# Hybrid streaming layer on one core: bonus spreads and products moved between the sums of squares, gate products issued ahead of the scale spread, two GpSimd products moved to VectorE

## Chip, cores and metric

One core of one Trainium2 chip. The metric is the device time of one execution in microseconds (us); lower is better. Kernels are compared by the median of several runs.

## The reference, cut to what matters

The kernel computes one layer for 640 tokens (a prompt of 512 and 8 streams of 16) with a width of 1024: RMSNorm, one input projection, a convolution branch and an RWKV-7 branch side by side, their merge, cross attention to 256 memory tokens, SwiGLU. The change touches what stands directly ahead of the RWKV recurrence and directly behind it:

```python
w_log = -jax.nn.softplus(-(p["w0"] + jnp.tanh(wd) @ p["w_up"]).astype(f32)) - 0.5
decay = jnp.exp(-jnp.exp(w_log))
a = jax.nn.sigmoid((p["a0"] + ad @ p["a_up"]).astype(f32))
g = jax.nn.sigmoid(gd) @ p["g_up"]
kk = (kf * p["k_k"].astype(f32)).reshape(hs)
kk = kk / jnp.maximum(jnp.sqrt(jnp.sum(kk * kk, -1, keepdims=True)), 1e-12)
kf = kf * (1.0 + (a - 1.0) * p["k_a"].astype(f32))
...
y, new_wkv = _wkv7(rh, decay.reshape(hs), kh, vh, kk, a.reshape(hs), wkv_state.astype(f32))
mu = jnp.mean(y, -1, keepdims=True)
var = jnp.mean(jnp.square(y - mu), -1, keepdims=True)
y = ((y - mu) * lax.rsqrt(var + EPS_GN)).reshape(B, T, D_RWKV)
y = y * p["ln_x_g"].astype(f32) + p["ln_x_b"].astype(f32)
bonus = jnp.sum(rh * kh * p["r_k"].astype(f32), -1, keepdims=True) * vh
y = y + bonus.reshape(B, T, D_RWKV)
rwkv_out = (y.astype(xn.dtype) * g) @ p["w_o_rwkv"]
```

The sums over a head (64 channels) give 16 rows of 640 numbers, one row for each head; to multiply by them they have to be spread back over the 128 channels of a tile.

## The kernel before

Activations lie with channels on the partitions: 1024 channels are `DT` = 8 tiles of 128 x 640. The program is written by hand, one instruction stream for each engine, and semaphores order the engines; an engine runs its stream in the order of the code, and a wait holds back all that is behind it. A weight matrix is worked off in slots: a DMA into `raw`, ScalarE's rounded part `whi` (L360), GpSimd's rest `wlo` (L371), and TensorE's three products (`dense`, L393).

**The preparation of the recurrence** is a loop over the 8 tiles j. TensorE makes the two low-rank products of tile j into `ps[0]` and `ps[1]` (L1961, L1963), then spreads `rn`, the inverse norms of the heads, into `ps[2]` (L1970), then adds `p_rk` of tile j-1 to the bonus sums in `ps[3]` (`head_sum`, L1942). ScalarE's `low_rank(j+1)` (L1242 to L1245) reads `ps[0]` and `ps[1]`; its three Exp of tile j (L1270 to L1275) stand behind that in its stream. VectorE has seven instructions for a tile, each of which counts up `prep_dve`: the scan (L1576, `p_L`), `p_kk` (L1578), `p_kf` (L1581), `p_b2` (L1583, which the profile calls `p_b`), `p_rk` (L1588), `bt` (L1592, behind ScalarE's last Exp), and the `ar` of index 0 (L1595). GpSimd has two, `kt` (L1839) and the `ar` of index 1 (L1840), which count up `prep_pool`. All buffers exist twice. The recurrence begins when TensorE, VectorE and ScalarE have seen the whole of `prep_dve` and `prep_pool` and the bonus sums have been copied to `bon48` (ScalarE L1283, VectorE L1604).

**Behind the recurrence** `ar[:, j, 1, :]` holds y. Means: TensorE with `hmean` into `ps[j % 2]` (L1991), VectorE subtracts (L1610, `centred`). Squares: ScalarE (L1295) into `psq`, TensorE's `head_sum` into `ps[3]` (L1942). Then ScalarE's Sqrt (`dev16`), VectorE's reciprocal (L1612), its two halves into `rstd48` (L1615, L1617, `rl_ready`). Then the last loop over 8 tiles, here called the gate loop: TensorE spreads `rstd48` into `ps[0]` (L2003) and `bon48` into `ps[1]` (L2008) and makes the gate product g into `ps[2 + j % 2]` (L2015); VectorE scales y (L1626), multiplies v by the spread bonus (L1631, `bv`), adds both with `ln_x_b` (L1633) and multiplies by the gate (L1639, `po`); ScalarE copies `po` to `yoh` (L1300), and GpSimd makes the rest `yol` (L1850). The product with `w_o_rwkv` ("orwkv") follows when all `po` are done.

Of the kernel before, what the change touches and what calls it, by code (L numbers as in the profile page):

```python
# [15 lines left out]
ALU = mybir.AluOpType  # L16
# [10 lines left out]
HALF = NT // 2  # L27
# [49 lines left out]
def program(nc, io):  # L77
    ctx = ExitStack()
    with ctx:
# [208 lines left out]
        def by_stream(a):  # L288
# [6 lines left out]
            cn_ready ct_ready cs_ready ch_ready cl_ready stored lw_in  # L295
            rn_ready z_ready tz_ready kf_ready rnb_ready e_ready prep_dve prep_pool bonus_ready bonus_in
            pool_waits scb_made sck_made bk_made v_made nd_part nd_ready inv_step xd_in x_made sck_in bkt_in v_in t_ready t_new x_ready
            x_new rhs_ready rhs_in u_psum u_in s_ready s_sum s_new y_ready y_in mask_in
            pst_ready ps_in um_ready ns_out pr_zero states_in bonus_used ns_sum mb_ready g3_ready
            post_dve rows_zero erow_ready bonus_low rh_ready rl_ready po_ready yh_ready yl_ready mt_in merge_dve mg_ready mgh_ready mgl_ready res_in mem_in h_added mk_in mvt_in q_in mvx_ready mv_in             sp_ready mx_ready ex_ready pn_ready ptp_ready pt_in o_ready oh_ready ol_ready ost_in xm_in             kc_used vc_used ft_ready fs_ready fh_ready fhh_ready             fhl_ready y_done all_stored gup_in""".split()  # L300
# [845 lines left out]
        def _(act):  # L1146
# [89 lines left out]
            def low_rank(j):  # L1236

                s = j % 2
                act.wait_ge(S["z_ready"], j + 1)
                if j >= 2:  # L1240
                    act.wait_ge(S["prep_dve"], 7 * (j - 2) + 4)
# [9 lines left out]
            def rate_factor(j):  # L1251

                act.wait_ge(S["tz_ready"], 3 * j + 2)
                if j >= 2:
                    act.wait_ge(S["prep_dve"], 7 * (j - 2) + 5)
                    act.wait_ge(S["prep_pool"], 2 * (j - 2) + 2)
                nc.scalar.activation(p_kf[j % 2][:], p_ta[j % 2][:], ACT.Identity, scale=par[:, 16 + j:17 + j], bias=par[:, 24 + j:25 + j])\
                    .then_inc(S["kf_ready"], 1)
# [4 lines left out]
            for j in range(DT):  # L1263
                s = j % 2
                if j + 1 < DT:
                    low_rank(j + 1)
                act.wait_ge(S["prep_dve"], 7 * j + 1)
                if j >= 2:
                    act.wait_ge(S["prep_pool"], 2 * (j - 2) + 2)
                nc.scalar.activation(p_e1[s][:], p_L[s][:], ACT.Exp, scale=-DECAY / 2).then_inc(S["e_ready"], 1)  # L1270
# [136 lines left out]
        def _(dve):  # L1407
# [156 lines left out]
            for j in range(DT):  # L1564
                s = j % 2

                def made(n):
                    dve.wait_ge(S["prep_dve"], 7 * j + n)

# [16 lines left out]
                if j >= 2:  # L1586
# [193 lines left out]
        def _(pool):  # L1780
# [110 lines left out]
        def _(pe):  # L1891
# [64 lines left out]
            for j in range(DT):  # L1956
# [30 lines left out]
            for j in range(DT):  # L1987
# [4 lines left out]
                last.then_inc(S["mb_ready"], 1)  # L1992
            for j in range(DT):
                pe.wait_ge(S["square_ready"], j + 13)
                head_sum(j, psq[j % 2], S["square_summed"] if j < DT - 1 else S["var_ready"])
            pe.wait_ge(S["rl_ready"], 1)
            pe.wait_ge(S["erow_ready"], 1)
            for j in range(DT):
                cols = slice(P * j, P * j + P)
                if j:  # L2000
                    pe.wait_ge(S["post_dve"], 4 * j - 3)
                for h in range(2):
                    last = nc.tensor.matmul(cut(ps[0], h), erow48[:, cols], rstd48[:, h * HALF:(h + 1) * HALF], start=True, stop=True)  # L2003
                last.then_inc(S["g3_ready"], 1)
                if j:
                    pe.wait_ge(S["post_dve"], 4 * j - 2)
                for h in range(2):
                    last = nc.tensor.matmul(cut(ps[1], h), erow48[:, cols], bon48[:, h * HALF:(h + 1) * HALF], start=True, stop=True)  # L2008
                last.then_inc(S["g3_ready"], 1)
                if j == 1:  # L2010
# [212 lines left out]
```

## Time and profile before

| | |
|---|---|
| median of 3 runs | 1700.61 us (1696.54 to 1701.82) |
| the profiled execution's own time | 1696.31 us |
| its span, first to last instruction | 1694.6 us |
| TensorE busy (matmuls) | 1535.2 us, 91% of the span |
| VectorE busy | 844.9 us, 50% |
| GpSimd busy | 560.9 us, 33% |
| ScalarE busy | 478.2 us, 28% |

PEclk in a window is the clock granted to TensorE as a share of its full 2.4 GHz. Busy shares are means over the whole program. In the profile's slices TensorE stands at 9 tenths in most, and lower in a few; the granted clock of TensorE is lower in some of these too. The stages that the change touches are a small part of the span, and what bounds them is read in windows and in the timeline of each engine. In rows of windows the columns are the stretch, its length, the busy time and count of PE, PEld, DVE, ACT and POOL, PEclk, the share of DMA and GB/s. Times in the rows are us from the span's start; "idle before" names what ended a wait.

### The profile page before, as it was taken

What the parts mean: (1) busy time and instruction counts of PE and PEld (TensorE: products, weight loads), DVE (VectorE), ACT (ScalarE), POOL (GpSimd) and SP (SyncE); (2) the same over time, 40 slices, a digit from 0 to 9 for tenths busy, and PEclk for the clock granted to TensorE, in tenths of its full rate; (3) what the DMA queues carried; (4) which work ended last, traced back from release to release, by engine and by line L of the source; (5) the groups of instructions that cost most, each with busy time, mean ns of one, the idle gap of its engine ahead of it and who ended that gap; (6) DMA issues with size and microseconds to landing.
All of it is one profiled execution on the core that took longest, in us unless ns stands there. A gap on an engine that the chain in (4) does not pass through costs nothing.

```text
span 1694.6 us, 34717 instructions
## 1 busy us (share of the span) xinstructions
PE 1535.2 (91%) x14036; PEld 1425.6 (84%) x14036; DVE 844.9 (50%) x1172; ACT 478.2 (28%) x735; POOL 560.9 (33%) x340
## 2 busy tenths in 40 slices
PE   6999999998875899988979999869999999999995
PEld 5899999997523799974779899529999999999995
DVE  5489999704497666347426750335522112211246
ACT  4222222224551232412222342422333212211221
POOL 3655552035361000001444113005544334433441
PEclk9999999999866899987799999889999999999997
DMA  4122235223300111213131352361222222222222
GB/s 151 63 74 74 74 81 82 74 104 109 113 0 9 17 15 16 62 60 145 38 149 63 125 173 74 155 261 62 75 74 74 75 75 74 74 74 75 74 80 81
DMA packets 75847, 141.00 MB, mean 83 GB/s; under 512 B 43328, under 2 KB 46016, under 8 KB 73712
## 3 DMA queue, kind: packets, MB, share of 16 engines
q1 hardware_dynamic: 71760, 134.30, 24.8%
q0 software_dynamic: 1280, 5.24, 0.8%
q8 instruction: 67, 1.10, 0.3%
q10 hardware_dynamic: 2720, 0.20, 0.1%
q14 instruction: 20, 0.16, 0.0%
HBM read 124.76 MB, written 12.99 MB: 81 GB/s over the span
## 4 chain that ended last, share of the span: by engine, by line
PE 30%; issue 18%; POOL 9%; DVE 6%; ACT 2%; DMA 1%; SPq 1%; POOLq 0%; DVEq 0%; ACTq 0%; PEldq 0%
PE ps L393 16%; PE ps L498 9%; POOL wlo L371 7%; POOL hdl L1881 2%; PE ps L2064 1%; DMA kc<-in_kc 1%; DVE ar L1633 1%; PE ps L1991 1%; PE ps L2073 1%; PE ps L1942 1%; DVE wlo L341 1%; ACT pex L1351 0%; ACT whi L335 0%; PE ps L434 0%; DVE ht L1775 0%
## 5 line engine op out<-in xcount | busy, mean ns | idle before, releaser
L371 POOL TENSOR_TENSOR wlo<-raw,whi 128x1024 fp32r<-128x1024 f32 x149 | 375.2, 2518 | 535.5 <-ACT whi L360 535.2
L360 ACT ACTIVATE whi<-raw 128x1024 fp32r<-128x1024 f32 x158 | 166.8, 1055 | 288.4 <-PE ps L393 277.7
L393 PE MATMUL ps<-fnl,whi 128*128 128x320 f32 x704 | 160.8, 309 | 0.0
L393 PE MATMUL ps<-fnh,whi 128*128 128x320 f32 x704 | 160.4, 309 | 0.0
L393 PE MATMUL ps<-fnh,wlo 128*128 128x320 f32 x704 | 160.3, 309 | 0.0
L393 PE MATMUL ps<-xnl,whi 128*128 128x320 f32 x672 | 153.8, 310 | 2.9 <-POOL wlo L371 1.5
L393 PE MATMUL ps<-xnh,wlo 128*128 128x320 f32 x672 | 153.2, 309 | 0.0
L393 PE MATMUL ps<-xnh,whi 128*128 128x320 f32 x672 | 153.0, 309 | 0.0
L393 PEld LDWEIGHTS ps<-fnl,whi 128*128 128x128 f32 x704 | 117.7, 188 | 0.3
L393 PEld LDWEIGHTS ps<-fnh,whi 128*128 128x128 f32 x704 | 117.8, 188 | 0.0
L393 PEld LDWEIGHTS ps<-fnh,wlo 128*128 128x128 f32 x704 | 117.7, 188 | 0.0
L1477 DVE SCALAR_TENSOR_TENSOR acc<-up,vec,acc 128x512 f32<-128x512 f32 x240 | 116.2, 552 | 0.0
L393 PEld LDWEIGHTS ps<-xnl,whi 128*128 128x128 f32 x672 | 112.4, 188 | 3.8 <-POOL wlo L371 1.8
L393 PEld LDWEIGHTS ps<-xnh,wlo 128*128 128x128 f32 x672 | 112.3, 188 | 0.0
L393 PEld LDWEIGHTS ps<-xnh,whi 128*128 128x128 f32 x672 | 112.3, 188 | 0.0
L1672 DVE TENSOR_TENSOR ht<-ht,ps 128x640 f32 x40 | 32.9, 822 | 142.5 <-PE ps L393 142.5
L393 PE MATMUL ps<-hdl,whi 128*128 128x320 f32 x352 | 80.4, 309 | 1.2 <-POOL hdl L1881 1.2
L393 PE MATMUL ps<-hdh,wlo 128*128 128x320 f32 x352 | 80.2, 309 | 0.0
L393 PE MATMUL ps<-hdh,whi 128*128 128x320 f32 x352 | 80.1, 309 | 0.0
L1759 DVE TENSOR_TENSOR fgt<-ps,rstdc 128x640 f32<-128x640 f32 x22 | 18.1, 825 | 113.2 <-PE ps L393 113.0
L1843 POOL MEMSET erows<- 48x1024 f32 x1 | 0.9, 945 | 211.6 <-PE ps L498 211.6
L1765 DVE SCALAR_TENSOR_TENSOR fut<-ps,rstdc 128x640 f32<-128x640 f32 x22 | 18.1, 825 | 99.2 <-PE ps L393 99.2
(334 smaller groups left out, 3331.7 us busy)
## 6 DMA issues: line engine op xcount, KB each, us to landing
raw<-in_slots SPq DMA_DIRECT2D x174, 512.0 KB, 3.3
kc<-in_kc SPq DMA_DIRECT2D x4, 2048.0 KB, 8.9
vc<-in_vc SPq DMA_DIRECT2D x8, 1024.0 KB, 8.4
xin<-in_x SPq DMA_DIRECT2D x4, 640.0 KB, 7.8
tmp_g<-tmp POOLq DMA_DIRECT2D x8, 320.0 KB, 2.5
tmp_m<-pr POOLq DMA_DIRECT2D x8, 320.0 KB, 3.6
m1t<-tmp_m SPq DMA_DIRECT2D x1, 2560.0 KB, 12.7
t2t<-tmp_g SPq DMA_DIRECT2D x1, 2560.0 KB, 18.6
```

The costliest lines, as they stand in the source:

```text
L341: nc.vector.tensor_tensor(wlo[m % 2][:].rearrange("p a b -> p (a b)"), raw4[(m - MK) % 4][:], whi[m % 2][:].rearrange("p a b -> p (a b)"). ...
L360: nc.scalar.activation(whi[s][:].rearrange("p a b -> p (a b)"), raw[s][:], ACT.Copy).then_inc(S["w_hi"], 1)
L371: on.tensor_tensor(wlo[s][:].rearrange("p a b -> p (a b)"), raw[s][:], whi[s][:].rearrange("p a b -> p (a b)").bitcast(F32), ALU.subtract) ...
L393: last = nc.tensor.matmul(cut(ps[s], h, n), a[:, k, :], b[:, k, h * w:(h + 1) * w], start=(k == 0 and q == 0), stop=(k == k_tiles - 1 and ...
L498: last = nc.tensor.matmul(out[h], lhsT[h], rhs[h], start=start, stop=stop)
L1477: return nc.vector.scalar_tensor_tensor(out=dst, in0=src, scalar=v1("w_dw", tap + TAPS * j), in1=dst, op0=ALU.mult, op1=ALU.add)
L1633: nc.vector.scalar_tensor_tensor(out=y, in0=y, scalar=v1("ln_x_b", j), in1=bv[:], op0=ALU.add, op1=ALU.add)\
L1672: nc.vector.tensor_tensor(tile_of(ht, 2 * i + s), tile_of(ht, 2 * i + s), span(ps[s]), ALU.add)\
L1759: nc.vector.tensor_tensor(fgt[:], span(ps[0]), rstd3[:], ALU.mult).then_inc(psum_free[0], 1)
L1765: nc.vector.scalar_tensor_tensor(out=fut[:], in0=span(ps[1]), scalar=0.5, in1=rstd3[:], op0=ALU.mult, op1=ALU.mult)\
L1881: nc.gpsimd.tensor_tensor(tile_of(hdl, i), fhd[:], tile_of(hdh, i).bitcast(F32), ALU.subtract).then_inc(S["fhl_ready"], 1)
L1942: last = nc.tensor.matmul(cut(ps[3], h)[0:16, :], const("head_sum")[:, 16 * j:16 * j + 16], src[:, h * HALF:(h + 1) * HALF], start=(j == 0 ...
```

## The change

Three edits. In the preparation, the two products of GpSimd move to the end of VectorE's seven instructions, so that `prep_dve` counts 9 for a tile and `prep_pool` is gone. Between the sums of squares, TensorE spreads the bonus of tile j into `ps[j % 2]` behind `head_sum` of tile j, and VectorE multiplies v by it in place. In the gate loop, the gate product has a function of its own, `gate_up(j)`: tiles 0 and 1 are made ahead of the loop, and tile j + 2 behind the spread of `rstd48` for tile j; that spread goes to `ps[j % 2]`; VectorE has three instructions for a tile where it had four.

```diff
--- before.py
+++ after.py
@@ the preparation, ScalarE
-                    act.wait_ge(S["prep_dve"], 7 * (j - 2) + 5)
-                    act.wait_ge(S["prep_pool"], 2 * (j - 2) + 2)
+                    act.wait_ge(S["prep_dve"], 9 * (j - 2) + 8)
...
@@ the preparation, VectorE
                 dve.wait_ge(S["tz_ready"], 3 * j + 3)
-                if j >= 2:
-                    dve.wait_ge(S["prep_pool"], 2 * (j - 2) + 2)
+                if j:
+                    made(0)
                 done(nc.vector.tensor_tensor_scan(p_L[s][:], smask[:], p_l[s][:], 0.0, ALU.mult, ALU.add))
...
+                made(5)
+                done(nc.vector.tensor_tensor(kt[:, j, :], p_kf[s][:], p_L[s][:], ALU.mult))
+                done(nc.vector.tensor_tensor(ar[:, j, 1, :], ar[:, j, 1, :], p_e1[s][:], ALU.mult))
...
@@ behind the recurrence, VectorE
+            for j in range(DT):
+                dve.wait_ge(S["g3_ready"], j + 1)
+                nc.vector.tensor_tensor(vt[:, j, :], vt[:, j, :], span(ps[j % 2]), ALU.mult).then_inc(S["post_dve"], 1)
+            dve.wait_ge(S["post_dve"], DT)
             dve.wait_ge(S["dev_ready"], 3)
             nc.vector.reciprocal(rstd16[:], dev16[:]).then_inc(S["inv_ready"], 1)
...
-                dve.wait_ge(S["g3_ready"], 3 * j + 1)
-                nc.vector.scalar_tensor_tensor(out=y, in0=y, scalar=v1("ln_x_g", j), in1=span(ps[0]), op0=ALU.mult, op1=ALU.mult)\
+                dve.wait_ge(S["g3_ready"], DT + j + 1)
+                nc.vector.scalar_tensor_tensor(out=y, in0=y, scalar=v1("ln_x_g", j), in1=span(ps[j % 2]), op0=ALU.mult, op1=ALU.mult)\
                     .then_inc(S["post_dve"], 1)
-                dve.wait_ge(S["g3_ready"], 3 * j + 2)
-                if j:
-                    made(0)
-                nc.vector.tensor_tensor(bv[:], vt[:, j, :], span(ps[1]), ALU.mult).then_inc(S["post_dve"], 1)
+                made(1)
+                nc.vector.scalar_tensor_tensor(out=y, in0=y, scalar=v1("ln_x_b", j), in1=vt[:, j, :], op0=ALU.add, op1=ALU.add)\
+                    .then_inc(S["post_dve"], 1)
                 made(2)
-                nc.vector.scalar_tensor_tensor(out=y, in0=y, scalar=v1("ln_x_b", j), in1=bv[:], op0=ALU.add, op1=ALU.add)\
-                    .then_inc(S["post_dve"], 1)
-                made(3)
-                dve.wait_ge(S["g3_ready"], 3 * j + 3)
+                dve.wait_ge(S["yg_ready"], j + 1)
...
@@ the preparation, GpSimd
-            for j in range(DT):
-                s = j % 2
-                await_(pool, S["prep_dve"], 7 * j + 5)
-                await_(pool, S["e_ready"], 4 * j + 3)
-                nc.gpsimd.tensor_tensor(kt[:, j, :], p_kf[s][:], p_L[s][:], ALU.mult).then_inc(S["prep_pool"], 1)
-                nc.gpsimd.tensor_tensor(ar[:, j, 1, :], ar[:, j, 1, :], p_e1[s][:], ALU.mult).then_inc(S["prep_pool"], 1)
...
@@ behind the recurrence, TensorE
             for j in range(DT):
+                cols = slice(P * j, P * j + P)
                 pe.wait_ge(S["square_ready"], j + 13)
                 head_sum(j, psq[j % 2], S["square_summed"] if j < DT - 1 else S["var_ready"])
-            pe.wait_ge(S["rl_ready"], 1)
-            pe.wait_ge(S["erow_ready"], 1)
-            for j in range(DT):
+                if j == 0:
+                    pe.wait_ge(S["erow_ready"], 1)
+                    pe.wait_ge(S["centred"], DT + 4)
+                if j >= 2:
+                    pe.wait_ge(S["post_dve"], j - 1)
+                for h in range(2):
+                    last = nc.tensor.matmul(cut(ps[j % 2], h), erow48[:, cols], bon48[:, h * HALF:(h + 1) * HALF], start=True, stop=True)
+                last.then_inc(S["g3_ready"], 1)
+
+            def gate_up(j):
                 cols = slice(P * j, P * j + P)
...
                 if j == 1:
                     pe.wait_ge(S["dev_ready"], 3)
                 if j >= 2:
                     pe.wait_ge(S["po_ready"], j - 1)
                 for h in range(2):
                     last = nc.tensor.matmul(cut(ps[2 + j % 2], h), gup[:, cols], sgd[:, h * HALF:(h + 1) * HALF], start=True, stop=True)
+                last.then_inc(S["yg_ready"], 1)
+
+            gate_up(0)
+            gate_up(1)
+            pe.wait_ge(S["rl_ready"], 1)
+            for j in range(DT):
+                cols = slice(P * j, P * j + P)
+                pe.wait_ge(S["post_dve"], DT + (3 * (j - 2) + 1 if j >= 2 else 0))
+                for h in range(2):
+                    last = nc.tensor.matmul(cut(ps[j % 2], h), erow48[:, cols], rstd48[:, h * HALF:(h + 1) * HALF], start=True, stop=True)
                 last.then_inc(S["g3_ready"], 1)
+                if j + 2 < DT:
+                    gate_up(j + 2)
```

Where the instructions stand now, at the places that the prediction speaks of. First VectorE in the preparation, from the `bt` of tile 0 to the `p_rk` of tile 1. Before:

```order
L1592 SCALAR_TENSOR_TENSOR bt<-p_b_107,p_L_95 128x640 [waits prep_dve,e_ready]
L1595 SCALAR_TENSOR_TENSOR ar<-p_kk_105,p_m_97 128x640 [waits rn_ready]
L1576 SCALAR_TENSOR_TENSOR p_L_96<-smask,p_l_94 128x640 [waits tz_ready]
L1578 SCALAR_TENSOR_TENSOR p_kk_106<-kt,vec,ps 128x640 [waits rnb_ready]
L1581 TENSOR_TENSOR p_kf_104<-p_kf_104,kt 128x640 [waits kf_ready]
L1583 SCALAR_TENSOR_TENSOR p_b_108<-p_ta_102,p_kk_106 128x640 [waits prep_dve]
L1588 SCALAR_TENSOR_TENSOR p_rk_110<-ar,vec,p_kf_104 128x640 [waits prep_dve]
```

And in the changed kernel:

```order
L1588 SCALAR_TENSOR_TENSOR bt<-p_b_107,p_L_95 128x640 [waits prep_dve,e_ready]
L1591 SCALAR_TENSOR_TENSOR ar<-p_kk_105,p_m_97 128x640 [waits rn_ready]
L1594 TENSOR_TENSOR kt<-p_kf_103,p_L_95 128x640 [waits prep_dve]
L1595 TENSOR_TENSOR ar<-ar,p_e_99 128x640
L1572 SCALAR_TENSOR_TENSOR p_L_96<-smask,p_l_94 128x640 [waits prep_dve,tz_ready]
L1574 SCALAR_TENSOR_TENSOR p_kk_106<-kt,vec,ps 128x640 [waits rnb_ready]
L1577 TENSOR_TENSOR p_kf_104<-p_kf_104,kt 128x640 [waits kf_ready]
L1579 SCALAR_TENSOR_TENSOR p_b_108<-p_ta_102,p_kk_106 128x640 [waits prep_dve]
L1584 SCALAR_TENSOR_TENSOR p_rk_110<-ar,vec,p_kf_104 128x640 [waits prep_dve]
```

The products of `kt` and of the second `ar` have come in ahead of tile 1's scan, and the scan has a wait on `prep_dve`. The next place is TensorE at the start of the gate loop (`ps<-rstd` is the spread of the scale, `ps<-bon` that of the bonus, `ps<-sgd,gup` the gate product; each has two halves). Before, tiles 1 and 2:

```order
L2003 MATMUL ps<-rstd_152,erow_150 128x320 [waits post_dve]
L2003 MATMUL ps<-rstd_152,erow_150 128x320
L2008 MATMUL ps<-bon_65,erow_150 128x320 [waits post_dve]
L2008 MATMUL ps<-bon_65,erow_150 128x320
L2015 MATMUL ps<-sgd,gup 128x320 [waits dev_ready]
L2015 MATMUL ps<-sgd,gup 128x320
L2003 MATMUL ps<-rstd_152,erow_150 128x320 [waits post_dve]
L2003 MATMUL ps<-rstd_152,erow_150 128x320
L2008 MATMUL ps<-bon_65,erow_150 128x320 [waits post_dve]
L2008 MATMUL ps<-bon_65,erow_150 128x320
L2015 MATMUL ps<-sgd,gup 128x320 [waits po_ready]
L2015 MATMUL ps<-sgd,gup 128x320
```

And in the changed kernel, from `gate_up(0)` to the first half of the scale spread of tile 2:

```order
L2003 MATMUL ps<-sgd,gup 128x320 x2
L2003 MATMUL ps<-sgd,gup 128x320 [waits dev_ready]
L2003 MATMUL ps<-sgd,gup 128x320
L2013 MATMUL ps<-rstd_152,erow_150 128x320 [waits post_dve,rl_ready]
L2013 MATMUL ps<-rstd_152,erow_150 128x320
L2003 MATMUL ps<-sgd,gup 128x320 [waits po_ready]
L2003 MATMUL ps<-sgd,gup 128x320
L2013 MATMUL ps<-rstd_152,erow_150 128x320 [waits post_dve]
L2013 MATMUL ps<-rstd_152,erow_150 128x320
L2003 MATMUL ps<-sgd,gup 128x320 [waits po_ready]
L2003 MATMUL ps<-sgd,gup 128x320
L2013 MATMUL ps<-rstd_152,erow_150 128x320 [waits post_dve]
```

The bonus spread is gone from the loop, and the gate product that now stands between the scale spreads of tiles 0 and 1 is that of tile 2, with a wait on `po_ready`: the wait of tile 2 is for the `po` of tile 0, and that of tile 3 for the `po` of tile 1. Last, TensorE between the sums of squares of the changed kernel, where before only the rows of `psq` stood:

```order
L1933 MATMUL ps<-psq_154,cst 16x320 [waits square_ready]
L1933 MATMUL ps<-psq_154,cst 16x320
L1993 MATMUL ps<-bon_65,erow_150 128x320 [waits post_dve]
L1993 MATMUL ps<-bon_65,erow_150 128x320
L1933 MATMUL ps<-psq_155,cst 16x320 [waits square_ready]
L1933 MATMUL ps<-psq_155,cst 16x320
L1993 MATMUL ps<-bon_65,erow_150 128x320 [waits post_dve]
L1993 MATMUL ps<-bon_65,erow_150 128x320
```

A bonus spread has come in behind the sum of every tile, the last one behind the sum of tile 7.

## Rows read from the trace of the kernel before

**Rows 1.** Windows: preparation, means and squares, gate loop; busy of PE, PEld, DVE, ACT, POOL, then clock.
```profile
449.00:524.00 75.00, 49.02 (x120) 18.82 (x120) 64.68 (x58) 40.92 (x78) 38.70 (x16) 0.59 0.00 0
...
760.00:784.00 24.00, 17.82 (x64) 8.04 (x64) 11.83 (x11) 7.96 (x10) 0.00 (x0) 0.94 0.78 285
784.00:818.00 34.00, 30.80 (x65) 18.06 (x66) 31.17 (x33) 5.94 (x9) 10.77 (x7) 0.50 0.00 0
```
**Rows 2.** Timeline of VectorE in the preparation: start, duration, line, idle before.
```profile
458.86 2.16 DVE L1595 SCALAR_TENSOR_TENSOR ar<-p_kk,p_m 128x640 f32<-128x640 f32 x1
460.94 2.82 DVE L1576 TENSOR_TENSOR_SCAN p_L<-smask,p_l 128x640 f32<-128x640 f32 x1
...
464.45 0.81 DVE L1581 TENSOR_TENSOR p_kf<-p_kf,kt 128x640 f32<-128x640 f32 x1
...
466.72 0.81 DVE L1592 SCALAR_TENSOR_TENSOR bt<-p_b,p_L 128x640 f32<-128x640 f32 x1
...
468.19 1.48 DVE L1576 TENSOR_TENSOR_SCAN p_L<-smask,p_l 128x640 f32<-128x640 f32 x1
...
470.36 1.32 DVE L1581 TENSOR_TENSOR p_kf<-p_kf,kt 128x640 f32<-128x640 f32 x1
...
475.62 0.83 DVE L1592 SCALAR_TENSOR_TENSOR bt<-p_b,p_L 128x640 f32<-128x640 f32 x1 [1.06 <-ACT p_L L1275]
...
518.69 0.81 DVE L1592 SCALAR_TENSOR_TENSOR bt<-p_b,p_L 128x640 f32<-128x640 f32 x1
...
523.29 0.48 DVE L1603 MEMSET sd<- 128x512 f32 x1 [3.06 <-POOL ar L1840]
```
**Rows 3.** Timeline of GpSimd in the preparation, tile 0.
```profile
458.27 2.06 POOL L1839 TENSOR_TENSOR kt<-p_kf,p_L 128x640 f32<-128x640 f32 x1 [14.91 <-ACT p_L L1275]
```
**Rows 4.** Timeline of TensorE: a norm spread, and the recurrence's start.
```profile
482.09 2.50 PE L1970 MATMUL ps<-rn,erow 16*128 16x320 f32 x4 [2.73 <-DVE p_kk L1578]
...
524.71 2.61 PE L498 MATMUL ps<-ar,bt 64*64 64x128 f32 x22 [3.57 <-DVE bon L1604]
```
**Rows 5.** Timeline of ScalarE: the copy of the bonus sums.
```profile
521.18 0.69 ACT L1283 ACTIVATE bon<-ps 16x640 fp32r<-16x640 f32 x1 [2.85 <-PE ps L1942]
```
**Rows 6.** Timeline of TensorE from the means to tile 1 of the gate loop.
```profile
759.93 9.17 PE L1991 MATMUL ps<-ar,hmean 128*128 128x320 f32 x32 [1.79 <-DVE ar L992]
769.03 8.79 PE L1942 MATMUL ps<-psq,cst 128*16 128x320 f32 x32
784.23 0.90 PE L2003 MATMUL ps<-rstd,erow 48*128 48x320 f32 x2 [6.41 <-DVE rstd L1617]
784.93 0.73 PE L2008 MATMUL ps<-bon,erow 48*128 48x320 f32 x2
785.59 2.50 PE L2015 MATMUL ps<-sgd,gup 128*128 128x320 f32 x4
788.02 0.90 PE L2003 MATMUL ps<-rstd,erow 48*128 48x320 f32 x2
```
**Rows 7.** Timeline of VectorE: the reciprocal and the gate loop.
```profile
778.67 4.14 DVE L1612 RECIPROCAL rstd<-dev 16x640 f32<-16x640 f32 x1 [8.71 <-ACT dev L1297]
...
783.36 0.81 DVE L1617 TENSOR_TENSOR rstd<-rstd,rstd 16x640 fp32r<-16x640 f32 x1
...
785.25 0.88 DVE L1626 SCALAR_TENSOR_TENSOR ar<-ar,vec,ps 128x640 f32<-128x640 f32 x1 [1.07 <-PE ps L2003]
786.05 0.81 DVE L1631 TENSOR_TENSOR bv<-vt,ps 128x640 f32<-128x640 f32 x1
786.89 0.89 DVE L1633 SCALAR_TENSOR_TENSOR ar<-ar,vec,bv 128x640 f32<-128x640 f32 x1
...
790.61 1.58 DVE L1633 SCALAR_TENSOR_TENSOR ar<-ar,vec,bv 128x640 f32<-128x640 f32 x1
...
816.36 0.82 DVE L1639 TENSOR_TENSOR po<-ar,ps 128x640 f32<-128x640 f32 x1
```
**Rows 8.** Timeline of GpSimd in the gate loop, tile 0.
```profile
789.97 1.54 POOL L1850 TENSOR_TENSOR yol<-po,yoh 128x640 fp32r<-128x640 f32 x1 [44.28 <-ACT yoh L1300]
```

More of the change, by code:

```diff
@@ L295, in program @@
             cn_ready ct_ready cs_ready ch_ready cl_ready stored lw_in
-            rn_ready z_ready tz_ready kf_ready rnb_ready e_ready prep_dve prep_pool bonus_ready bonus_in
+            rn_ready z_ready tz_ready kf_ready rnb_ready e_ready prep_dve bonus_ready bonus_in
             pool_waits scb_made sck_made bk_made v_made nd_part nd_ready inv_step xd_in x_made sck_in bkt_in v_in t_ready t_new x_ready
             x_new rhs_ready rhs_in u_psum u_in s_ready s_sum s_new y_ready y_in mask_in
-            pst_ready ps_in um_ready ns_out pr_zero states_in bonus_used ns_sum mb_ready g3_ready
+            pst_ready ps_in um_ready ns_out pr_zero states_in bonus_used ns_sum mb_ready g3_ready yg_ready
             post_dve rows_zero erow_ready bonus_low rh_ready rl_ready po_ready yh_ready yl_ready mt_in merge_dve mg_ready mgh_ready mgl_ready res_in mem_in h_added mk_in mvt_in q_in mvx_ready mv_in             sp_ready mx_ready ex_ready pn_ready ptp_ready pt_in o_ready oh_ready ol_ready ost_in xm_in             kc_used vc_used ft_ready fs_ready fh_ready fhh_ready             fhl_ready y_done all_stored gup_in""".split()
@@ L1240, in low_rank @@
                 if j >= 2:
-                    act.wait_ge(S["prep_dve"], 7 * (j - 2) + 4)
+                    act.wait_ge(S["prep_dve"], 9 * (j - 2) + 4)
                 nc.scalar.activation(p_l[s][:], span(ps[0]), ACT.Tanh, scale=0.5, bias=par[:, j:j + 1]).then_inc(S["tz_ready"], 1)
@@ L1266, in _ @@
                     low_rank(j + 1)
-                act.wait_ge(S["prep_dve"], 7 * j + 1)
-                if j >= 2:
-                    act.wait_ge(S["prep_pool"], 2 * (j - 2) + 2)
+                act.wait_ge(S["prep_dve"], 9 * j + 1)
                 nc.scalar.activation(p_e1[s][:], p_L[s][:], ACT.Exp, scale=-DECAY / 2).then_inc(S["e_ready"], 1)
@@ L1283, in _ @@
             nc.scalar.activation(bon48[0:16, :], span(ps[3])[0:16, :], ACT.Copy).then_inc(S["bonus_in"], 1)
-            act.wait_ge(S["prep_dve"], 7 * DT)
-            act.wait_ge(S["prep_pool"], 2 * DT)
+            act.wait_ge(S["prep_dve"], 9 * DT)
             rec_act(act)
@@ L1567, in made @@
                 def made(n):
-                    dve.wait_ge(S["prep_dve"], 7 * j + n)
+                    dve.wait_ge(S["prep_dve"], 9 * j + n)
                 def done(ins):
@@ L1573, in _ @@
                 dve.wait_ge(S["tz_ready"], 3 * j + 3)
-                if j >= 2:
-                    dve.wait_ge(S["prep_pool"], 2 * (j - 2) + 2)
+                if j:
+                    made(0)
                 done(nc.vector.tensor_tensor_scan(p_L[s][:], smask[:], p_l[s][:], 0.0, ALU.mult, ALU.add))
@@ L1596, in _ @@
                                                     op0=ALU.mult, op1=ALU.mult))
-            dve.wait_ge(S["prep_pool"], 2 * DT)
-            dve.wait_ge(S["prep_dve"], 7 * DT)
+                made(5)
+                done(nc.vector.tensor_tensor(kt[:, j, :], p_kf[s][:], p_L[s][:], ALU.mult))
+                done(nc.vector.tensor_tensor(ar[:, j, 1, :], ar[:, j, 1, :], p_e1[s][:], ALU.mult))
+            dve.wait_ge(S["prep_dve"], 9 * DT)
             dve.wait_ge(S["e_ready"], 4 * DT)
@@ L1622, in made @@
                 def made(n):
-                    dve.wait_ge(S["post_dve"], 4 * j + n)
-                dve.wait_ge(S["g3_ready"], 3 * j + 1)
-                nc.vector.scalar_tensor_tensor(out=y, in0=y, scalar=v1("ln_x_g", j), in1=span(ps[0]), op0=ALU.mult, op1=ALU.mult)\
+                    dve.wait_ge(S["post_dve"], DT + 3 * j + n)
+                dve.wait_ge(S["g3_ready"], DT + j + 1)
+                nc.vector.scalar_tensor_tensor(out=y, in0=y, scalar=v1("ln_x_g", j), in1=span(ps[j % 2]), op0=ALU.mult, op1=ALU.mult)\
                     .then_inc(S["post_dve"], 1)
-                dve.wait_ge(S["g3_ready"], 3 * j + 2)
-                if j:
-                    made(0)
-                nc.vector.tensor_tensor(bv[:], vt[:, j, :], span(ps[1]), ALU.mult).then_inc(S["post_dve"], 1)
+                made(1)
+                nc.vector.scalar_tensor_tensor(out=y, in0=y, scalar=v1("ln_x_b", j), in1=vt[:, j, :], op0=ALU.add, op1=ALU.add)\
+                    .then_inc(S["post_dve"], 1)
                 made(2)
-                nc.vector.scalar_tensor_tensor(out=y, in0=y, scalar=v1("ln_x_b", j), in1=bv[:], op0=ALU.add, op1=ALU.add)\
-                    .then_inc(S["post_dve"], 1)
-                made(3)
-                dve.wait_ge(S["g3_ready"], 3 * j + 3)
+                dve.wait_ge(S["yg_ready"], j + 1)
                 if j >= 2:
@@ L1965, in _ @@
                 if j:
-                    pe.wait_ge(S["prep_dve"], 7 * (j - 1) + 2)
+                    pe.wait_ge(S["prep_dve"], 9 * (j - 1) + 2)
                 else:
@@ L1972, in _ @@
                 if j:
-                    pe.wait_ge(S["prep_dve"], 7 * (j - 1) + 5)
+                    pe.wait_ge(S["prep_dve"], 9 * (j - 1) + 5)
                     head_sum(j - 1, p_rk[(j - 1) % 2], S["bonus_used"])
-            pe.wait_ge(S["prep_dve"], 7 * (DT - 1) + 5)
+            pe.wait_ge(S["prep_dve"], 9 * (DT - 1) + 5)
             head_sum(DT - 1, p_rk[(DT - 1) % 2], S["bonus_ready"])
@@ L1979, in _ @@
             pe.wait_ge(S["bonus_low"], 1)
-            pe.wait_ge(S["prep_dve"], 7 * DT)
-            pe.wait_ge(S["prep_pool"], 2 * DT)
+            pe.wait_ge(S["prep_dve"], 9 * DT)
             pe.wait_ge(S["mask_in"], 64)
@@ L1993, in _ @@
             for j in range(DT):
+                cols = slice(P * j, P * j + P)
                 pe.wait_ge(S["square_ready"], j + 13)
                 head_sum(j, psq[j % 2], S["square_summed"] if j < DT - 1 else S["var_ready"])
-            pe.wait_ge(S["rl_ready"], 1)
-            pe.wait_ge(S["erow_ready"], 1)
-            for j in range(DT):
-                cols = slice(P * j, P * j + P)
[L2000 to L2009, printed above, removed]
+                if j == 0:
[7 more added lines that the diff above has]
+            def gate_up(j):
+                cols = slice(P * j, P * j + P)
                 if j == 1:
```

## Prediction

> **What bounds the kernel now.** Most of the span is the dense products, which the change leaves alone. So I went by windows to the three stages that it touches [rows 1]: the preparation of the recurrence (75 us; VectorE busy 64.7, TensorE 49.0 at a granted clock of 0.59), the means and squares (24 us, clock 0.94), and the gate loop (34 us; VectorE busy 31.2, TensorE 30.8 at a clock of 0.50, which is the lower level, 1.2 GHz, all through). No dense product runs beside them; TensorE enters the recurrence as soon as VectorE lets it [rows 4], and "orwkv" is held until the last `po`. Each microsecond in these stages is one of the span.
>
> In the timeline of VectorE in the preparation I read three things. Its starts are close together, but some instructions last much longer than the same ones elsewhere: L1595 takes 2.16 us and the scan behind it 2.82, while another scan takes 1.48 [rows 2]; GpSimd's products begin just ahead of the long ones, at 458.27 [rows 3]. In every second tile VectorE also waits for ScalarE's last Exp (1.06 us ahead of the `bt` of tile 2 [rows 2]). At the end it waits 3.06 us for GpSimd's last product, ahead of a memset and the last use of the bonus sums.
>
> **The preparation.** I take the starts of `bt` as marks: tile 1 at 466.72, tile 7 at 518.69, so 8.66 us for a tile. What would VectorE need alone? From starts of neighbours without collision [rows 2]: `p_kf`, `p_b2`, `p_rk` 466.72 - 464.45 = 2.27; `bt` and `ar` 468.19 - 466.72 = 1.47; scan and `p_kk` 470.36 - 468.19 = 2.17; together 5.91. The two new products have no row on this engine. Bounds: not below half of the 1.47 of `bt` and `ar`, which have the same two SBUF inputs and size, not above the 2.82 of the collided scan, for which no partner is left here. I take 0.74 each, and 0.07 for the scan's new wait on the product ahead of it: W = 7.45.
>
> There is a second limit. The `bt` of tile j waits for ScalarE's Exp of tile j, which stands behind `low_rank(j+1)`, which waits for TensorE's products of tile j+1, which are queued behind the bonus sum of tile j-1, which waits for `p_rk` of tile j-1. From the `bt` of tile 1, which starts when `p_rk` is done, to the waiting `bt` of tile 2 that is 475.62 - 466.72 = 8.90 = C. The change takes nothing out of this chain. If two tiles run C and then W, they take 8.90 + 7.45 = 16.35, 8.2 for a tile. New marks: `ar` of tile 0 still starts at 458.86; 0.74 + 0.74 + 0.81 for it and the two products, 2.17 and 2.27 to the `bt` of tile 1 give 465.6; three pairs later 514.7. From the mark of tile 7 to TensorE's first product of the recurrence it was 524.71 - 518.69 = 6.02 [rows 4]; of this GpSimd's wait goes. What is late next is the copy of the bonus sums, 521.18 + 0.69 = 521.87 [rows 5], against the memset at 523.29, so 1.4 less: 4.6. The new VectorE work behind the mark (0.74 + 0.74 + 0.74 + 0.81 = 3.0) ends before that copy, 3.2 behind the mark. TensorE starts at 519.3, **5.4 us earlier**. Bounds: all tiles at W, 9.8 earlier; all tiles at C, 1.1 earlier.
>
> **The squares.** Seven bonus spreads now stand ahead of the last `head_sum`. One takes 785.59 - 784.93 = 0.66 at the lower clock [rows 6]; the sums, 8.79 / 8 = 1.10 for a tile, run at the upper one, where I take half, 0.33: 2.3 us, and 4.6 if not. VectorE's product of tile 7 (0.81, as `bv` [rows 7]) stands ahead of the reciprocal and has to wait for the eighth spread: 0.33 + 0.2 for its tail and the hand-over (785.25 is 0.12 behind the end of the scale spread) + 0.81 = 1.35 behind the last sum, where the reciprocal now starts 0.9 behind it (778.67 against 769.03 + 8.79): 0.45 more. The other seven products lie beside TensorE's sums. **2.8 us later** (2.3 to 5.1).
>
> **The gate loop.** Now: 784.23 to 816.36 + 0.82 = 817.18, so 32.95 us [rows 6, 7], nearly all VectorE's four instructions, the third lengthened from 0.89 to 1.58 by GpSimd's `yol`. The change takes one away. But it also puts the gate product of tile j+2 between the scale spreads of tiles j and j+1, and that product waits for the `po` of tile j, since it writes the bank that this reads. TensorE runs in order, so the scale spread of tile j+1, for which VectorE waits, is queued behind a wait for VectorE's last instruction of tile j. The two engines take turns. One turn: 0.05 hand-over (L1617 ends at 784.17, the spread starts at 784.23), the gate product 788.02 - 785.59 = 2.43, spread to VectorE's first instruction 785.25 - 784.23 = 1.02, then 0.88 + 0.03, 0.89 + 0.03 and 0.82, the 0.03 as between the end of `bv` and L1633: **6.15 us** for tiles 1 to 6. The third number is 0.89 and no more 1.58, because `yol` starts 1.0 behind the end of `po` [rows 7, 8] (ScalarE's copy stands between), when VectorE is idle. Tile 0: 1.02 + 0.91 + 0.92 + 0.82 = 3.67. Tile 7 has no gate product ahead: VectorE alone, 2.6, or 3.3 with the stretch of `yol`; I take 2.9. Sum 3.67 + 36.9 + 2.9 = 43.5 us, against 32.95: **10.5 us later**.
>
> On that stretch the Trainium skill (SBUF — State Buffer, Who interferes with whom) says that a VectorE instruction with two SBUF inputs and a GpSimd one that reads SBUF block each other for the whole of the one that began first. The row agrees: `yol` ends at 789.97 + 1.54 = 791.51, and L1633 at 792.19, 0.68 behind it. By the rule tile 7 would take 2.6, because VectorE comes first there, and the sum would be 0.3 less.
>
> The clock of the loop matters most. TensorE would stand idle 1.02 + 0.91 + 0.92 + 0.82 - 0.9 + 0.05 = 2.8 us in each turn. In the preparation, a spread of four passes that began after 2.73 us of idleness took 2.50 us [rows 4], the lower level's time. I take 1.2 GHz.
>
> **Sum.** -5.4 + 2.8 + 10.5 = +7.9 us on the profiled execution's 1696.3: 1704.2. The median of the runs shown, 1700.6, is 4.3 above that execution, so I forecast 1708 for a median.
>
> **Rivals.** *The upper clock in the gate loop*, the one on the other side. The gate product would take what `hmean` takes for a tile, 9.17 / 8 = 1.15 [rows 6], the spread about 0.6 for 1.02: a turn of 4.5, and the loop 3.2 + 27.0 + 2.9 = 33.1, nothing lost. Sum -5.4 + 2.8 + 0.2 = -2.4: 1698. For it: `hmean`'s loop held the upper level although it waits for VectorE too. Against it: its 9.17 us row has no idle stretch inside, and the old gate loop, with TensorE busy 30.8 of 34 us, ran at 0.50 all the same. The sign turns where a turn costs 4.8 us. The Trainium skill (TensorE: Matmul & The Clock Gate, Loop structure matters more than you think) says that VectorE copying a result out of PSUM doesn't break the warm clock if the next matmuls follow at once; by it the clock would hold, but here they don't follow at once. Chance 0.10.
>
> *VectorE alone bounds the preparation.* With GpSimd gone the period is a steady 7.45, TensorE's gaps get shorter, its clock rises more often and C falls below W. Gain 9.8, sum +3.5: 1704. For it: the clock of 0.59 is a mix, C was taken with sums at the lower level. Against: TensorE's gaps there stay. Chance 0.14.
>
> *The products bring next to nothing ahead of the recurrence*: C in every tile, gain 1.1 to 2.5, sum +11 to +12: 1712. Chance 0.08.
>
> *Both favourable ones together*: -6.8, 1694. Chance 0.03. My forecast has the rest, 0.65.
>
> **How the numbers follow.** The bounds of the sum at the lower clock run from +2.7 to +15. The range reaches from 1699, which takes in part of the case of the upper clock, to 1713. About 0.3%, 5.1 us, is what a measurement can tell from no change. The forecast and the third rival are slower by more; of the forecast's 0.65 I leave 0.05 within the bound, for a median that falls low. Same: 0.05, 0.14 and 0.09 of the first rival. Faster: 0.03 and 0.01. So 0.04, 0.28, 0.68.
>
> **What would show it.** In the changed trace: VectorE's scans and L1591 at 1.48 and 0.81 throughout, the recurrence's first product near 519; the reciprocal 2.8 later behind the start of the means; in the gate loop TensorE's gate products start just behind each `po`, 6.15 apart, with idle time put down to `po`, and VectorE's first instruction waits 3.4 us for each scale spread of tiles 1 to 6; clock 0.5. The prediction is wrong if those gate products take 1.2 us, if `po` come about 4 apart, or if the `bt` marks come 7.5 apart.

## Result and profile after

The changed kernel takes 1708.20 us (median of 6 runs, 1705.56 to 1710.08); the kernel before, over six runs by now, 1698.54. The ratio is 1.0052 (95% interval 1.0038 to 1.0066): about 9 us slower. The profiled execution has a span of 1704.3 us against 1694.6.

Where the 9.7 us of the two spans lie, from the starts of the instructions that bound each stage:

| stage | before | after | moved | forecast |
|---|---|---|---|---|
| up to the first scan | 448.86 | 448.62 | -0.2 | 0 |
| preparation, first scan to the recurrence's first product | 75.85 | 71.88 | -4.0 | -5.4 |
| recurrence, to the first product with `hmean` | 235.22 | 235.43 | +0.2 | 0 |
| means and squares, to the first scale spread | 24.30 | 30.64 | +6.3 | +2.8 |
| gate loop, to the end of the last `po` | 32.95 | 42.49 | +9.5 | +10.5 |
| all that follows | 877.42 | 875.24 | -2.2 | 0 |

First VectorE in the preparation of the changed kernel (timeline: start, duration, line, idle before), which answers to [rows 2]:

```profile
458.26 0.82 DVE L1591 SCALAR_TENSOR_TENSOR ar<-p_kk,p_m 128x640 f32<-128x640 f32 x1
459.00 0.82 DVE L1594 TENSOR_TENSOR kt<-p_kf,p_L 128x640 f32<-128x640 f32 x1
459.73 0.82 DVE L1595 TENSOR_TENSOR ar<-ar,p_e 128x640 f32<-128x640 f32 x1
460.66 1.49 DVE L1572 TENSOR_TENSOR_SCAN p_L<-smask,p_l 128x640 f32<-128x640 f32 x1
...
465.11 0.82 DVE L1588 SCALAR_TENSOR_TENSOR bt<-p_b,p_L 128x640 f32<-128x640 f32 x1
...
474.25 0.83 DVE L1588 SCALAR_TENSOR_TENSOR bt<-p_b,p_L 128x640 f32<-128x640 f32 x1 [1.49 <-ACT p_L L1272]
...
481.83 0.82 DVE L1588 SCALAR_TENSOR_TENSOR bt<-p_b,p_L 128x640 f32<-128x640 f32 x1
...
491.14 0.82 DVE L1588 SCALAR_TENSOR_TENSOR bt<-p_b,p_L 128x640 f32<-128x640 f32 x1 [1.65 <-ACT p_L L1272]
...
519.08 0.48 DVE L1601 MEMSET sd<- 128x512 f32 x1 [0.43 <-ACT bon L1280]
```

The long ones are gone: the `ar` that took 2.16 takes 0.82, the scan 1.49 for 2.82. The two new products start 0.74 after the instruction ahead of them. But every second `bt` still waits for ScalarE, and longer than before (1.49 and 1.65 against 1.06): the marks are 9.14, 7.58 and 9.31 apart. The memset now waits for the copy of the bonus sums instead of GpSimd.

TensorE from the means to the third turn of the gate loop, which answers to [rows 6]:

```profile
755.93 10.86 PE L1981 MATMUL ps<-ar,hmean 128*128 128x320 f32 x32 [1.78 <-DVE ar L992]
766.72 1.25 PE L1933 MATMUL ps<-psq,cst 128*16 128x320 f32 x4
767.90 0.56 PE L1993 MATMUL ps<-bon,erow 48*128 48x320 f32 x2
768.38 1.25 PE L1933 MATMUL ps<-psq,cst 128*16 128x320 f32 x4
...
779.56 0.56 PE L1993 MATMUL ps<-bon,erow 48*128 48x320 f32 x2
780.05 2.42 PE L2003 MATMUL ps<-sgd,gup 128*128 128x320 f32 x8
786.57 0.66 PE L2013 MATMUL ps<-rstd,erow 48*128 48x320 f32 x2 [4.10 <-DVE rstd L1619]
790.07 2.50 PE L2003 MATMUL ps<-sgd,gup 128*128 128x320 f32 x4 [2.83 <-DVE po L1637]
792.50 0.90 PE L2013 MATMUL ps<-rstd,erow 48*128 48x320 f32 x2
796.15 2.50 PE L2003 MATMUL ps<-sgd,gup 128*128 128x320 f32 x4 [2.75 <-DVE po L1637]
798.58 0.90 PE L2013 MATMUL ps<-rstd,erow 48*128 48x320 f32 x2
802.23 2.50 PE L2003 MATMUL ps<-sgd,gup 128*128 128x320 f32 x4 [2.75 <-DVE po L1637]
```

and VectorE beside it, which answers to [rows 7]:

```profile
787.36 0.88 DVE L1628 SCALAR_TENSOR_TENSOR ar<-ar,vec,ps 128x640 f32<-128x640 f32 x1 [0.84 <-PE ps L2013]
788.27 0.89 DVE L1631 SCALAR_TENSOR_TENSOR ar<-ar,vec,vt 128x640 f32<-128x640 f32 x1
789.19 0.82 DVE L1637 TENSOR_TENSOR po<-ar,ps 128x640 f32<-128x640 f32 x1
793.43 0.88 DVE L1628 SCALAR_TENSOR_TENSOR ar<-ar,vec,ps 128x640 f32<-128x640 f32 x1 [3.42 <-PE ps L2013]
```

The reader sees the turn: `po` of tile 0 ends at 790.01, the gate product of tile 2 starts at 790.07, the scale spread of tile 1 right behind it at 792.50, VectorE's next instruction at 793.43. Then the same again 6.08 later. Each engine's wait names the other, and in these turns they never overlap. The windows of the three stages in the changed kernel (stretch, length, busy time of PE, PEld, DVE, ACT, POOL, then the granted clock), which answer to [rows 1]:

```profile
448.00:520.00 72.00, 48.73 (x120) 18.95 (x120) 61.73 (x79) 41.64 (x79) 0.00 (x0) 0.65 0.00 0
...
756.00:786.50 30.50, 26.47 (x88) 12.60 (x88) 18.56 (x19) 7.97 (x10) 0.00 (x0) 0.94 0.62 224
786.50:829.00 42.50, 21.18 (x40) 10.86 (x40) 20.56 (x25) 5.15 (x7) 10.75 (x7) 0.50 0.00 0
```

In the gate loop TensorE and VectorE were busy 30.8 and 31.2 of 34 us; now they are busy 21.2 and 20.6 of 42.5. The two add up to 41.8 us, nearly the length of the stage.

### The profile page after: what moved, and what is told of

Its sections match the earlier page's. It is cut to its first block, busy times and chain, and to the rows that moved or that the text cites. A ratio compares the mean times of both kernels' runs of the same rounds, so it can differ in the third digit from the quotient of the medians.

```text
span 1704.3 us, 34691 instructions
## 1 busy us (share of the span) xinstructions
PE 1532.7 (90%) x14036; PEld 1422.2 (83%) x14036; DVE 836.5 (49%) x1188; ACT 477.9 (28%) x735; POOL 523.2 (31%) x324
## 4 chain that ended last, share of the span: by engine, by line
PE 32%; issue 18%; POOL 9%; DVE 6%; ACT 2%; DMA 1%; POOLq 0%; ACTq 0%; DVEq 0%; SPq 0%; PEldq 0%
PE ps L393 16%; PE ps L498 10%; POOL wlo L371 7%; POOL hdl L1872 2%; PE ps L2064 1%; PE ps L2003 1%; DMA kc<-in_kc 1%; PE ps L1981 1%; PE ps L1933 1%; DVE wlo L341 1%; PE ps L2073 0%; DVE ar L1631 0%; DVE ar L1628 0%; ACT pex L1347 0%; ACT whi L335 0%
```

## Experiments

Theory: the gate loop is slow because the scale spread of tile j+1 is queued behind a gate product that waits for the `po` of tile j. Rivals: the bonus spreads between the sums are the loss, or the lower clock of the gate products is. For the preparation: the chain over TensorE and ScalarE limits every second tile, against VectorE alone. All ratios are against the kernel before, measured beside each kernel on the same chip (1698.7 us in both groups of four). The changed kernel's 1708.20 was not measured beside these runs but beside a kernel before at 1698.5, so differences from it rest on medians of the kernel before that agree to 0.2 us.

**Each half alone.** Run `prep_only` is the kernel before with the edits to the preparation, `post_only` the kernel before with those behind the recurrence.

> The kernel before with the first edit alone: the products of kt and of the second ar on VectorE instead of GpSimd. Theory: the preparation gets about 4 us shorter, as between the two profiles (75.9 to 71.9 us), with bt marks alternately 7.6 and 9.3 apart, and nothing later takes it back: 1698.5 - 4.0 = 1694.5. Rival A: the gain is lost to a later wait (a DMA or a clock): 1698.5. Rival B: VectorE alone bounds it, marks 7.5 apart: 1689.

> The kernel before with the edits behind the recurrence alone. Theory: the edits add up, so squares +6.3 and gate loop +9.5, less some 2 us that come back later: +14 to +16 against before, 1713. Rival: the means ran slower in the changed kernel because of what the preparation left behind (clock), so that the squares cost 4.6 and the sum is +12 to +13: 1711.

Measured: `prep_only` 1694.72 us, ratio 0.9975 (0.9962 to 0.9987); `post_only` 1711.89, 1.0083 (1.0061 to 1.0104). So the two halves have opposite signs, -4.0 and +13.2, and their sum, +9.2, is what the whole change did. In `prep_only` the preparation takes 72.27 us, with marks 9.27 and 7.59 apart in turn; the loop behind the recurrence takes 32.93, as before. In `post_only` the gate loop takes 42.38, in turns of 6.08. The time of `post_only` lies between its two expectations. What decides is the profile: its means took 9.1 us, not 10.8, as the rival had it. But the rival's reason, something that the preparation left behind, isn't shown: `prep_only` has the new preparation, and its means took 9.1 us too.

**The order of two products.** Run `spread_first` is the changed kernel with one exchange in TensorE's loop:

```diff
+            spread(0)
             for j in range(DT):
-                spread(j)
+                if j + 1 < DT:
+                    spread(j + 1)
                 if j + 2 < DT:
                     gate_up(j + 2)
```

(`spread(j)` stands for the wait and the two halves of the scale spread, word for word as in the change.)

> The changed kernel, with the scale spread of tile j+1 ahead of the gate product of tile j+2 in TensorE's order and nothing else changed. Theory (the engines take turns because the scale spread is queued behind the wait for po): the turns go, a tile costs what the slower of TensorE (0.70 + 2.43 = 3.1 at the lower clock) and VectorE (2.6 to 3.3) needs, the loop takes about 27 us instead of 42.5, so 16 less than the changed kernel: 1692. Rival (the loss comes from the bonus spreads between the sums, or from the lower clock of the gate products): the loop keeps over 38 us and the time stays above 1704.

Measured: 1692.73 us, ratio 0.9958 (0.9944 to 0.9972), 15.5 below the changed kernel and on the other side of the kernel before. The loop takes 27.21 us. TensorE in it:

```profile
792.25 2.50 PE L2003 MATMUL ps<-sgd,gup 128*128 128x320 f32 x4 [2.30 <-DVE po L1637]
794.68 0.90 PE L2012 MATMUL ps<-rstd,erow 48*128 48x320 f32 x2
795.51 2.50 PE L2003 MATMUL ps<-sgd,gup 128*128 128x320 f32 x4
797.94 0.90 PE L2012 MATMUL ps<-rstd,erow 48*128 48x320 f32 x2
```

The gate products still take 2.50 us each, and the granted clock in the loop is 0.51, so the lower clock is still there:

```profile
788.70:816.00 27.30, 21.01 (x40) 10.81 (x40) 24.01 (x25) 5.16 (x7) 12.12 (x7) 0.51 0.00 0
```

The lower clock alone isn't the cause: with the same products at nearly the same clock the loop is 15 us shorter. It does bear on the length of a turn (see `gate_twice` below), and no run here has the turns at the upper clock. Nor are the bonus spreads the cause of the slow loop, since they stand where they stood; what they cost ahead of the reciprocal (see the squares below) stays.

**The same by another way.** Run `own_tile` leaves the bonus spreads between the sums too, but makes each gate product behind the scale spread of its own tile, with none ahead of the loop:

```diff
-            gate_up(0)
-            gate_up(1)
...
-                if j + 2 < DT:
-                    gate_up(j + 2)
+                gate_up(j)
```

> The changed kernel with the bonus spreads where the change put them, but each gate product behind the scale spread of its own tile, as it stood before (none ahead of the loop). Theory of turns: the wait of a gate product is then for the po of two tiles back and holds nothing up; TensorE needs 3.1 and VectorE 2.6 to 4.0 for a tile, the loop takes 29 to 30 us for 42.5 and the time is 1696. Rival (the three-instruction loop itself or the bonus spreads cost it): above 1704.

Measured: 1692.62 us, ratio 0.9963 (0.9950 to 0.9976), the same as `spread_first`. The loop takes 27.07 us, a tile every 3.26:

```profile
789.43 0.90 PE L2011 MATMUL ps<-rstd,erow 48*128 48x320 f32 x2 [6.45 <-DVE rstd L1619]
790.26 2.50 PE L2003 MATMUL ps<-sgd,gup 128*128 128x320 f32 x4
792.69 0.90 PE L2011 MATMUL ps<-rstd,erow 48*128 48x320 f32 x2
793.52 2.50 PE L2003 MATMUL ps<-sgd,gup 128*128 128x320 f32 x4
```

TensorE has no gap: 0.83 + 2.43 = 3.26 is its own work. I expected 29 to 30 us and had put VectorE too high.

**More of the suspected cost.** Run `gate_twice` makes each gate product of tiles 2 to 7 twice (the second overwrites the first with the same numbers):

```diff
-                for h in range(2):
+                for h in [0, 1] * (2 if j >= 2 else 1):
```

> The changed kernel with each gate product of tiles 2 to 7 made twice into the same bank (the second overwrites the first with the same numbers). Theory: these products stand in every turn, so each of six turns grows by 2.43 us: +14.6 on the changed kernel, 1722.8; less if the longer work lifts the clock (at the upper one two products take what one takes now: +0 to +3). Rival (gate products lie beside VectorE's work, and the loss is elsewhere): under +2 with the clock still at 0.5.

Measured: 1717.46 us, ratio 1.0104 (1.0088 to 1.0119): 9.3 above the changed kernel, neither 14.6 nor under 3. TensorE in its loop:

```profile
792.33 3.96 PE L2003 MATMUL ps<-sgd,gup 128*128 128x320 f32 x8 [2.83 <-DVE po L1637]
796.22 0.56 PE L2013 MATMUL ps<-rstd,erow 48*128 48x320 f32 x2
799.53 4.63 PE L2003 MATMUL ps<-sgd,gup 128*128 128x320 f32 x8 [2.75 <-DVE po L1637]
804.09 0.90 PE L2013 MATMUL ps<-rstd,erow 48*128 48x320 f32 x2
```

The added products do stand in every turn (the loop takes 52.37 us, turns 7.2 to 8.2 long), but eight passes in a row take 3.96 to 4.64 us instead of twice 2.43, 4.9: the clock rises while they run, in some turns as far as the spread behind them (0.56 for 0.90). The work is on the path, and part of what it should cost comes back through the clock: a turn grows by 1.1 to 2.1 us, not by 2.4.

**The chain in the preparation.** Run `low_first` is the changed kernel with TensorE's loop in another order:

```diff
+            low_products(0)
             for j in range(DT):
-                low_products(j)
...
+                if j + 1 < DT:
+                    low_products(j + 1)
                 if j:
                     pe.wait_ge(S["prep_dve"], 9 * (j - 1) + 5)
                     head_sum(j - 1, p_rk[(j - 1) % 2], S["bonus_used"])
```

(`low_products(j)` stands for the two low-rank products with their wait; the norm spread is left out here.)

> The changed kernel with TensorE's order in the preparation altered: the two low-rank products of tile j+1 directly behind the norm spread of tile j, ahead of the bonus sum of tile j-1. Theory (every second tile waits for the chain p_rk, bonus sum, low-rank products, Tanh, Exp): the chain no longer starts at p_rk, bt marks come 7.6 apart in all tiles instead of 7.6 and 9.3 in turn, the preparation takes 66.7 us for 71.9, and the time falls by 5: 1703. Rival (VectorE waits in every second tile because ScalarE itself is late, or the clock sets it): marks stay at 9 in every second tile, gain under 1.5: 1707.

Measured: 1703.92 us, ratio 1.0030 (1.0018 to 1.0043), 4.3 below the changed kernel. VectorE in its preparation:

```profile
465.38 0.82 DVE L1588 SCALAR_TENSOR_TENSOR bt<-p_b,p_L 128x640 f32<-128x640 f32 x1
...
468.50 1.49 DVE L1572 TENSOR_TENSOR_SCAN p_L<-smask,p_l 128x640 f32<-128x640 f32 x1
...
472.95 0.82 DVE L1588 SCALAR_TENSOR_TENSOR bt<-p_b,p_L 128x640 f32<-128x640 f32 x1
```

The `bt` of tile 2 no longer waits. All six marks are 7.57 or 7.58 apart, and the stage takes 66.23 us for 71.88. Only the head of the chain was moved, and the waits went with it. The profiled execution of this kernel has a span of 1704.6 us, no less than that of the changed kernel: its recurrence took 238.1 us, where that of the changed kernel took 235.4. The gain is read from the stage and from the medians.

**Both orders, and the worth of the moved bonus.** `low_and_spread` has both exchanges in the changed kernel; `low_old_tail` has the preparation of `low_first` and everything behind the recurrence as before.

> The changed kernel with both orders of TensorE altered: low-rank products ahead of the bonus sum, scale spread of tile j+1 ahead of the gate product of tile j+2. Theory: both gains add: 1692.7 - 5 = 1687.7. Rival: the second gain goes where the first went (a later stage takes it back): 1691 to 1693.

> The kernel before with the preparation's edit and with low-rank products ahead of the bonus sum, everything behind the recurrence as before. Theory: 1694.7 - 5 = 1689.7. Against the run with both orders altered it tells what the moved bonus spreads are worth once the turns are gone: the squares cost 4.7 more (6.3 with the slower means) and the loop 5.7 less, so the two should lie within 2 us of each other. Rival (the moved bonus spreads are worth their place): this one is over 3 us slower than the other.

Measured: 1686.76 us, ratio 0.9926 (0.9913 to 0.9940), and 1689.94, 0.9948 (0.9934 to 0.9962). The gains of the two orders add up (-15.5 and -4.3 are -19.8; measured -21.4 against the changed kernel). `low_and_spread` is the fastest kernel of this study, 12 us below the kernel before. The two differ by 3.2 us, a little over what I had set as the mark between the theory and the rival, with intervals that overlap slightly: with the turns gone, the moved bonus spreads are probably worth something. By the spread of six runs of each I estimate between 0 and 7 us, and these runs don't settle how much. Their profiles show both sides: 14.30 us from the first sum to the reciprocal against 9.65, the loop 27.44 against 32.94. These two stages together account for only 0.85 us in favour of the moved spreads.

## Why the prediction was right, step by step

**The turns of the gate loop** were right in mechanism and size: 6.08 us for the 6.15 forecast, idle 2.75 for 2.8, clock 0.50, the loop 42.5 for 43.5. The 1.0 too much is six times 0.07 in the turns, 0.2 in the first spread, which still ran partly at the upper clock (0.66 for 0.90), and 0.3 in tile 7. There the collision went as the rule of the Trainium skill (SBUF — State Buffer, Who interferes with whom) would have it: VectorE's L1631 was first and took 0.89, and GpSimd's `yol` was the one lengthened:

```profile
827.44 2.16 POOL L1841 TENSOR_TENSOR yol<-po,yoh 128x640 fp32r<-128x640 f32 x1 [4.55 <-ACT yoh L1296]
```

so that tile 7 took 2.57 us, its lower bound. `spread_first` and `own_tile` show that the turns are the cause. In `gate_twice` the added work took part in them.

**The rival of the upper clock** did not come in the changed kernel. The two runs of the loop without turns show that the lower clock alone doesn't make the loss: it is there too (0.51 and 0.50), and the loss is gone. What the turns would cost at the upper clock no run shows; the 4.5 us for a turn stays an estimate. In `gate_twice`, with more work in each turn, the clock rises in part.

**The preparation** was right in its mechanism (alternating C and W, shown by `low_first`) and off in a size. W was 7.58 for 7.45, since the scan's new wait on the product ahead costs 0.92 - 0.74 = 0.18 and not 0.07. C was 9.14 to 9.33 for 8.90, mis-sized in the term that I took from one place in the old trace. The traces show where the first pair (465.11 to 474.25) grew: in TensorE's low-rank products. Here are the third pass of the first of them and ScalarE's first Tanh behind it, before:

```profile
470.48 0.48 PE L1961 MATMUL ps<-lora,lw 64*128 64x320 f32 x1
...
471.30 0.79 ACT L1242 ACTIVATE p_l<-ps,par 128x640 f32<-128x640 f32 x1 [4.28 <-PE ps L1963]
```

and after:

```profile
468.87 0.71 PE L1952 MATMUL ps<-lora,lw 64*128 64x320 f32 x1
...
469.93 0.79 ACT L1242 ACTIVATE p_l<-ps,par 128x640 f32<-128x640 f32 x1 [4.51 <-PE ps L1954]
```

The passes ahead of this one take 0.90 and 0.74 in both. ScalarE starts 471.30 - 466.72 = 4.58 behind the mark before and 469.93 - 465.11 = 4.82 behind it after; from there to the next mark it is 4.32 in both. So the 0.24 is TensorE's: the old pair had its last two low-rank passes at the upper clock (0.48 and 0.43), the new one only its last. In the third pair, which took 9.33, all of them take 0.74 or more. Over the three pairs the marks took 515.63 - 465.11 = 50.5 us for 49.05, and that is the 1.4 by which the stage missed. Together -4.0 for -5.4.

**The squares** were mis-sized, +6.3 for +2.8. The term that failed is "where I take half, 0.33": from the start of a bonus spread to the next sum it is 768.38 - 767.90 = 0.48 at a granted clock of 1.00, and each sum takes 1.18 where it took 1.10, together 1.67 for a tile: +4.65 up to the reciprocal, within my bounds of 2.3 to 5.1. Why a spread between sums costs more than half of 0.66 was not tried. The other 1.7 us are the means, 10.79 for 9.1; that is a term I had at nothing, and with it the stage lies outside my bounds. It is TensorE's clock, as the first 3 us of the means show, before and after:

```profile
759.93:762.93 3.00, 3.00 (x11) 2.02 (x12) 1.39 (x2) 0.73 (x1) 0.00 (x0) 1.00 0.86 266
```
```profile
755.93:758.93 3.00, 3.00 (x6) 1.95 (x7) 0.70 (x1) 0.00 (x0) 0.00 (x0) 0.54 0.86 269
```

In the 6 us ahead of these TensorE was busy for 3.7 us at a clock of 1.00 in both kernels, so its work just before doesn't tell them apart. In the other profiles the means take 10.6 to 10.8 in five kernels with the new squares and in `low_old_tail`, which has the old ones, and 9.1 in `prep_only` and `post_only`: no single edit goes with it. Each profile is one execution, and what makes the clock fall there is open.

**What follows the loop** was 2.2 shorter in the profile, which offsets most of that. Among all ten profiles this stretch varies from 875 to 879 us and the recurrence from 234 to 238 without a pattern in the edits, so I make nothing of it.

The errors of the terms, +1.4, +3.5, -1.0 and -2.2, nearly cancel; the sum, +7.9 for a measured 9 to 10, is better than its parts, and that is luck. So is the forecast of 1708 for a median of 1708.20: it started from the 1700.6 of three runs, and over six runs the kernel before takes 1698.5. The base was 2.1 us too high and the change nearly 2 us too small.

## What to carry to other kernels

Work issued "ahead" on an engine that runs in order is only ahead if its own wait is met by then. Look at what stands behind a prefetch in the queue: here a product for tile j+2 waited for the last instruction of tile j, and the small product for tile j+1, the one that the other engine needed next, stood behind it. Put the short instruction that the other engine waits for first, and the one that waits for the other engine last. And when an engine is relieved, ask which chain over the other engines is the next limit: its head may be moved without touching the work.

## What the runs showed of the hardware

A VectorE instruction with two SBUF inputs and a GpSimd one that reads SBUF hold each other up in both directions. In `spread_first` GpSimd's `yol` is first at 799.74, and L1631 at 799.79 takes 2.16 for 0.89; elsewhere VectorE is first and `yol` takes 2.16 for 1.54:

```profile
793.15 2.16 POOL L1841 TENSOR_TENSOR yol<-po,yoh 128x640 fp32r<-128x640 f32 x1 [49.39 <-ACT yoh L1296]
...
799.74 1.53 POOL L1841 TENSOR_TENSOR yol<-po,yoh 128x640 fp32r<-128x640 f32 x1 [2.48 <-ACT yoh L1296]
```

```profile
793.02 0.88 DVE L1631 SCALAR_TENSOR_TENSOR ar<-ar,vec,vt 128x640 f32<-128x640 f32 x1
...
799.79 2.16 DVE L1631 SCALAR_TENSOR_TENSOR ar<-ar,vec,vt 128x640 f32<-128x640 f32 x1
```

In `spread_first` the tiles come 2.57 us apart where VectorE is first and 4.01 where L1631 is the one held up (2.16); in a third kind of tile L1631 takes 1.40 and VectorE also waits 0.85 for the scale spread, 4.03 together. So its loop of 27.21 us, which I had forecast from the slower of two engines, is set by VectorE with these delays, while the 27.07 of `own_tile` is TensorE's own 3.26 for a tile: there L1631 stays at 0.89 and `yol` is the one that takes 2.2 us. Also unexpected: TensorE was at work in the old gate loop for 30.8 of 34 us and in `own_tile`'s for 25.6 us without a gap, at a granted clock of 0.50 throughout, while doubling the long products of the slow loop, with gaps of 2.75 us, brought the mean of its loop to 0.63.
